# The attention, memory and retention stages of a hybrid layer: a new order of their projections

**Trace summary.** The page is one execution under the profiler, slowest core; times in us unless marked ns, Lnnn a source line. Parts: engine busy times, 40 slices in busy tenths (PEclk is TensorE's granted clock), DMA queues, the critical chain, the costliest instruction groups (busy, mean ns, idle before and its releaser), DMA issues.

```text
span 1379.2 us, 18192 instructions
## 1 busy us (share of the span) xinstructions
PE 1201.7 (87%) x6200; PEld 1008.2 (73%) x6200; DVE 876.3 (64%) x1088; ACT 722.4 (52%) x840; POOL 354.6 (26%) x374
## 2 busy tenths in 40 slices
PE   5679999995499999489982999999999999999993
PEld 4468888894388888378872788887777777777872
DVE  4245555554534443346655888889888888888871
ACT  4234554454433332132221877777777777777761
POOL 0222211100233342201122332233333333332320
PEclk9769999998799999589985999999999999999996
DMA  6101111005512210156524899999999999999971
GB/s 241 67 28 50 39 39 39 9 9 202 180 62 77 85 62 24 36 196 214 202 90 144 309 375 371 365 358 352 359 372 351 362 352 358 363 364 362 357 259 21
DMA packets 60946, 279.34 MB, mean 203 GB/s; under 512 B 15184, under 2 KB 16992, under 8 KB 36320
## 3 DMA queue, kind: packets, MB, share of 16 engines
q1 hardware_dynamic: 51168, 261.85, 50.6%
q0 software_dynamic: 9728, 16.82, 4.9%
HBM read 265.75 MB, written 29.65 MB: 214 GB/s over the span
## 4 chain that ended last, share of the span: by engine, by line
DMA 25%; PE 17%; DVE 8%; issue 5%; ACT 3%; POOL 0%; SPq 0%; DVEq 0%; POOLq 0%; ACTq 0%
DMA weights_raw<-w_gate_dram 23%; PE pair L98 5%; PE pair L99 5%; PE pair L100 5%; DVE expert_l L1704 4%; DVE e_xtl L1920 3%; ACT e_xth L1819 2%; PE pair L1443 1%; PE bank L1478 1%; DMA e_xg<-hn_dram,e_ix 1%; PE pair L1865 0%; DMA e_ident<-ident_dram 0%; ACT expert_h L1700 0%; POOL row_dram L1376 0%; DMA row_ids<-row_dram 0%
## 5 line engine op out<-in xcount | busy, mean ns | idle before, releaser
L1704 DVE TENSOR_TENSOR expert_l<-weights_raw,expert_h 128x2048 fp32r<-128x2048 f32 x192 | 429.1, 2285 | 23.1 <-ACT expert_h L1700 22.8
L1700 ACT ACTIVATE expert_h<-weights_raw 128x2048 fp32r<-128x2048 f32 x192 | 365.9, 1914 | 132.6 <-DMA weights_raw<-w_gate_dram 79.7
L98 PE MATMUL pair<-expert_h,e_xth 128*128 128x512 f32 x512 | 207.1, 404 | 25.5 <-DVE e_xtl L1920 25.4
L100 PE MATMUL pair<-expert_h,e_xtl 128*128 128x512 f32 x512 | 201.6, 394 | 0.0
L99 PE MATMUL pair<-expert_l,e_xth 128*128 128x512 f32 x512 | 201.4, 393 | 0.0
L98 PEld LDWEIGHTS pair<-expert_h,e_xth 128*128 128x128 f32 x512 | 97.2, 190 | 54.4 <-issue 30.2
L1795 POOL DMA_INDIRECT out_dram<-e_y,e_ix_y x32 | 98.8, 3086 | 145.1 <-ACT e_y L1829 144.0
L100 PEld LDWEIGHTS pair<-expert_h,e_xtl 128*128 128x128 f32 x512 | 96.9, 189 | 22.2
L99 PEld LDWEIGHTS pair<-expert_l,e_xth 128*128 128x128 f32 x512 | 97.0, 190 | 18.8
L98 PE MATMUL pair<-expert_h,e_hth 128*128 128x512 f32 x256 | 103.4, 404 | 7.7 <-DVE e_htl L1924 7.7
L99 PE MATMUL pair<-expert_l,e_hth 128*128 128x512 f32 x256 | 101.1, 395 | 0.0
(11 more groups left out here) (282 smaller groups left out, 2354.9 us busy)
## 6 DMA issues: line engine op xcount, KB each, us to landing
weights_raw<-w_gate_dram SPq DMA_DIRECT2D x64, 1024.0 KB, 12.6
weights_raw<-w_up_dram SPq DMA_DIRECT2D x64, 1024.0 KB, 12.8
weights_raw<-w_down_dram SPq DMA_DIRECT2D x64, 1024.0 KB, 13.0
a_raw<-w_in_dram SPq DMA_DIRECT2D x8, 768.0 KB, 10.6
weights_raw<-w_in_dram SPq DMA_DIRECT2D x8, 640.0 KB, 5.8
a_xt<-x_turned_dram SPq DMA_DIRECT2D x8, 512.0 KB, 4.0
a_x<-x_dram SPq DMA_DIRECT2D x8, 512.0 KB, 4.7
b_xt<-x_turned_dram SPq DMA_DIRECT2D x8, 512.0 KB, 3.4
```

The source lines that it names most:

```text
L98: pe.matmul(out, ah, bh, start=first, stop=False, skip_group_check=True)
L100: return pe.matmul(out, al, bh, start=False, stop=last, skip_group_check=True)
L1700: act.activation(self.part(self.h, j), self.part(self.raw, j), ACT.Copy).then_inc(self.hi[j], 1)
L1704: eng.tensor_tensor(self.part(self.l, j), self.part(self.raw, j), self.part(self.h, j).bitcast(F32), ALU.subtract).then_inc(self.lo[j], 1)
```

**Old kernel.**

- median of 3 runs: 1378.19 us (1376.23 to 1381.26)
- profiled execution, its own time: 1381.01 us
- span of its trace: 1379.2 us
- TensorE matmuls busy: 1201.7 us (87%)
- VectorE busy: 876.3 us (64%)
- ScalarE busy: 722.4 us (52%)
- GpSimd busy: 354.6 us (26%)
- mean granted TensorE clock: 0.93

**Reference program.**

```python
xn = rms_norm(x, mix_norm_g)
qa, ka, va, qb, kb, vb, gb, qc = jnp.split(xn @ w_in, splits, axis=-1)
# A: 8 heads, own chunk of 64 and 8 chunks before it, relative bias, q and k normed by head
out_a = merge_heads(chunked_relpos_attention(rms_norm(qa), rms_norm(ka), va, rel_bias))
# B: 4 heads of retention with rotary phase, group norm and gate
qbh, kbh = rotary(qb, positions), rotary(kb, positions) * HEAD_DIM ** -0.5
out_b = silu(gb) * head_group_norm(chunkwise_retention(qbh, kbh, vb), ret_gn_g)
# C: 4 heads of attention into 256 memory rows
mem_n = rms_norm(mem, mem_norm_g)
k, v = jnp.split(mem_n @ w_mem_kv, 2, axis=-1)
out_c = merge_heads(softmax(rms_norm(qc) @ rms_norm(k).T * HEAD_DIM ** -0.5) @ v)
h = x + jnp.concatenate([out_a, out_b, out_c], axis=-1) @ w_out
y = h + hierarchical_moe(rms_norm(h, ffn_norm_g))
```

**Modification.**

- Stage A sums tile 0 first, with tile 1's queries beside it. Tile 1's keys follow, and its values are laid between the transposes of tile 0.
- In the loop over heads, queries and keys are projected two tiles ahead and values one tile ahead. `InTurn` keeps the order of the fills as one list. GpSimd's squares have two buffers, one for queries and one for keys.
- Stage M has no block of its own any more. Its loads, splits, 48 matmuls and the angles of the rotary tables are placed among the heads of tiles 5 to 7 of stage A. Its tiles lie in memory of attention weights that are used no more once tile 7's values are projected.
- Retention's raw weights, all eight strips, are loaded into that memory too, behind the memory weights. They are split in stage B. Tile 0 of stage B is summed strip by strip into three banks instead of bank by bank.

The core of the diff:

```diff
+class InTurn:
+    def __init__(self, c, name, turns, by_dve):
+        self.turns, self.by_dve = turns, by_dve
+        self.full, self.hi, self.lo = c.sem(f"{name}_full"), c.sem(f"{name}_hi"), c.sem(f"{name}_lo")
+    def wait_full(self, eng, t, f):
+        eng.wait_ge(self.full, self.turns.index((t, f)) + 1)
+    def wait_hi(self, eng, t, f):
+        eng.wait_ge(self.hi, self.turns.index((t, f)) + 1)
+    def wait_free(self, eng, t, f):
+        at = self.turns.index((t, f))
+        if f in self.by_dve:
+            eng.wait_ge(self.lo, len([g for _, g in self.turns[:at + 1] if g in self.by_dve]))
+        else:
+            eng.wait_ge(self.hi, at + 1)
+    def wait_before(self, eng, t, f):
+        at = self.turns.index((t, f))
+        if at:
+            self.wait_free(eng, *self.turns[at - 1])
+
...
         Q, K, QT0, V_, KT0, QT1, KT1 = range(7)
         QTS, KTS = (QT0, QT1), (KT0, KT1)
         EARLY = 2
-        pj = Filled(c, "a_pj", 7, [QT0, KT0, QT1, KT1], early=([QT0, QT1, KT0, KT1], [QT0, KT0, QT1, KT1]))
+        FIRST = [(0, QT0), (0, QT1), (0, KT0), (0, KT1), (2, Q)]
+        SLOTS = [None, (1, V_), (1, QT0), (1, KT0), (2, Q), (1, QT1), (1, KT1), (2, K)]
+        def pieces(t, h):
+            if SLOTS[h] is None:
+                return []
+            tile, f = t + SLOTS[h][0], SLOTS[h][1]
+            return [(tile, f)] if tile < NT and (tile, f) not in [(1, V_), (2, Q)] else []
+        pj = InTurn(c, "a_pj", FIRST + [p for t in range(NT) for h in range(AH) for p in pieces(t, h)], QTS + KTS)
         p_full, p_hi = c.sem("a_p_full"), c.sem("a_p_hi")
         BANKS = ((c.bank[1], c.bank[0], c.bank2[2][:, 0:512]), (c.bank2[0][:, 0:512], c.bank2[1][:, 0:512], c.bank2[2][:, 512:1024]))
-        TAKEN = [(0, Q), (0, K), (0, V_), (1, V_), (1, Q), (1, K)]
...
+            load_rows(2)
+            for half in range(2):
+                sp.dma_start(mgk[64 * half:64 * half + 64, :], d["kn_c"].rearrange("(p a) -> p a", a=1)).then_inc(m_const_in, 16)
+            sp.dma_start(pos[:], d["positions"]).then_inc(m_const_in, 16)
+            sp.dma_start(inv[:], d["inv_freq"].partition_broadcast(P)).then_inc(m_const_in, 16)
+            for t in range(3, NT):
+                load_turned(t)
                 load_rows(t)
-                if t >= 2:
-                    store(t - 2)
+                if t >= 4:
+                    store(t - 4)
+            store(NT - 4)
+            for m in range(MT):
+                if m == 0:
+                    sp.wait_ge(ssx_done, NT)
+                else:
+                    sp.wait_ge(mss_done, m)
+                sp.dma_start(mb[:], d["mem"][m * P:(m + 1) * P, :]).then_inc(m_in, 16)
+            store(NT - 3)
+            pj.wait_full(sp, LAST, V_)
+            sp.dma_start(mT[:, 0, :], d["mem_turned"][0]).then_inc(m_turned_in, 16)
+            WM.load(sp, range(KD))
+            sp.wait_ge(m_turned_in, 16)
+            sp.dma_start(mT[:, 1, :], d["mem_turned"][1]).then_inc(m_turned_in, 16)
+            B["load_turned"](sp, 0)
+            B["W"].load(sp, range(KD))
+            B["load_turned"](sp, 1)
...
+            take_early(0, Q)
+            take_early(0, K)
+            take_early(0, V_)
+            split_x(2)
             sum_squares(1)
-            for t, f in TAKEN[:4]:
-                take_early(t, f)
+            take_early(1, Q)
             act.wait_ge(gq8_set, 1)
-            take_early(1, Q)
             take(0, QT0)
+            take_early(1, K)
+            sum_squares(2)
             take(0, QT1)
-            take_early(1, K)
             take(0, KT0)
-            take(0, KT1)
+            take_early(1, V_)
             exps(0)
             exps(1)
+            take(0, KT1)
+            take(2, Q)
             for t in range(NT):
                 for h in range(AH):
                     n = t * AH + h
@@ -444,19 +557,36 @@
                         take(tile, f)
                     if n + 2 < N:
                         exps(n + 2)
-                    if h == 1 and t + 2 < NT:
-                        split_x(t + 2)
-                    if h == 3 and t + 2 < NT:
-                        sum_squares(t + 2)
+                    if h == 2 and t + 3 < NT:
+                        split_x(t + 3)
+                    if h == 3 and t + 3 < NT:
+                        sum_squares(t + 3)
                     if not short:
                         for tile, f in pieces(t, h):
                             take(tile, f)
+                    if t == BEFORE - 1 and h in (4, 6):
+                        mem_squares((4, 6).index(h))
+                    if t == BEFORE and h == 4:
+                        mem_turned(0)
+                    if t == BEFORE and h >= 5:
+                        WM.split_hi(act, h - 5)
+                    if t == LAST and h <= 1:
+                        WM.split_hi(act, 3 + 2 * h)
+                        WM.split_hi(act, 4 + 2 * h)
+                    if t == LAST and h == 2:
+                        WM.split_hi(act, 7)
+                        mem_turned(1)
+                    if t == LAST and h in (3, 5):
+                        mem_take((3, 5).index(h))
+            act.wait_ge(angles, 1)
+            act.activation(B["sin"][:], rest[:, 0], ACT.Sin)
+            act.activation(B["cos"][:], rest[:, 1], ACT.Sin)
...
+            def mem_product(m, k):
+                pe.wait_ge(WM.lo, k + 1)
+                if k == 0:
+                    pe.wait_ge(mt_lo, m + 1)
+                    if m:
+                        pe.wait_ge(kv_taken, m)
+                    else:
+                        pj.wait_free(pe, LAST, KT1)
+                at = slice(k * P, (k + 1) * P)
+                mm = product(pe, PJ[:], (mTh[:, m, at], mTl[:, m, at]), (WM.h[:, k, :], WM.l[:, k, :]), k == 0, k == KD - 1)
+                if k == KD - 1:
+                    mm.then_inc(kv_done, 1)
+            def mem_keys(m):
+                pe.wait_ge(kn_done, m + 1)
+                pe.wait_ge(kv_taken, MT)
+                for p in range(CH // 2):
+                    at = m * CW + p * P
+                    mm = pe.transpose(PJ[:, at:at + P], kn[:, m, p * P:(p + 1) * P], ident[:])
+                mm.then_inc(kt_done, 1)
             for k in range(KD):
+                if k < EARLY:
+                    pe.wait_ge(xt_lo, k + 1)
                 pe.wait_ge(W.lo, k + 1)
-                for t in range(EARLY):
-                    if k == 0:
-                        pe.wait_ge(xt_lo, t + 1)
-                    for j in range(3):
-                        cols = slice(j * AW, (j + 1) * AW)
-                        mm = product(pe, BANKS[t][j][:], (xTh[:, t, k * P:(k + 1) * P], xTl[:, t, k * P:(k + 1) * P]),
-                                     (W.h[:, k, cols], W.l[:, k, cols]), k == 0, k == KD - 1)
-                        if k == KD - 1:
-                            mm.then_inc(p_full, 1)
+                early(0, Q, k)
+                early(0, K, k)
+                early(0, V_, k)
+                for j in {0: (), 1: (0, 1)}.get(k, (k,)):
+                    early(1, Q, j)
+            for k in range(KD):
+                early(1, K, k)
             pe.wait_ge(const_in, CONSTS)
-            for f in pj.order(0):
+            for ks, f in ((range(3), QT0), (range(3, 6), QT1), (range(6, KD), KT0)):
                 fill(0, f)
+                for k in ks:
+                    early(1, V_, k)
             scores(0)
             scores(1)
+            fill(0, KT1)
+            fill(2, Q)
             for t in range(NT):
                 for h in range(AH):
                     n = t * AH + h
@@ -543,9 +706,16 @@
                         scores(n + 2)
                     for tile, f in pieces(t, h):
                         fill(tile, f)
+                    if t == LAST:
+                        for k in {0: (0, 1, 2), 1: (3, 4), 2: (5, 6), 3: (7,)}.get(h, ()):
+                            mem_product(0, k)
+                        for k in {4: range(4), 5: range(4, KD)}.get(h, ()):
+                            mem_product(1, k)
                     if n:
                         values(n - 1)
             values(N - 1)
+            for m in range(MT):
+                mem_keys(m)
...
 
-            for f in (QK, VG, QC):
-                project(0, f)
+            pe.wait_ge(xt_lo, 1)
+            for k in range(KD):
+                pe.wait_ge(W.lo, k + 1)
+                for f in (QK, VG, QC):
+                    mm = part(0, f, k)
+                    if k == KD - 1:
+                        mm.then_inc(pj.full, 1)
+            pe.wait_ge(const_in, CONSTS)
             pe.wait_ge(state0, 1)
...
+def shared(c, d, st, base):
+    nc = c.nc
+    B = {"base": base, "kt": sbuf(nc, st, "c_kt", [P, CH // 2, N_MEM]), "v": sbuf(nc, st, "c_v", [P, MT, CW]),
+         "cos": sbuf(nc, st, "b_cos", [P, NT, HD // 2]), "sin": sbuf(nc, st, "b_sin", [P, NT, HD // 2])}
+    low = nc.sbuf_base
+    sbuf(nc, st, "b_low", [P, KD, BCW])
```

(131 more changed lines are left out.)

306 lines of the change are left out of this document (98 added, 208 removed).

**Predicted.** TensorE was taken to set the pace where the change acts, except in two holes. 1378 less 20 us (start) and net 27 us (38 removed, memory sums returning) gave 1331; likeliest 1335 for lost clock, range 1322 to 1351 us.

**Outcome.** Run time went down by 1.7%.

The changed kernel takes 1355.85 us (1351.42 to 1359.72, 4 runs) against 1379.72 us for the kernel before: a ratio of 0.9826 with a 95% interval of 0.9803 to 0.9849, so 24 us are gained. Its profiled execution took 1354.3 us.

The account below looks back on a forecast made before the run.

Parts of the forecast that it names:

- the hole between attention and retention: From attention's end to retention's first transposes: 67 us shrink to about 28.5 us, which removes 38 us.
- two holes: Behind the first projections (50 to 95 us) and between attention and retention; filling them was the whole forecast gain.
- The start: Behind the first projections, 50 to 95 us: tile 1's sums and tile 2's queries fill tile 0's waits; 20 of 32 us gained.
- lost clock: Whole kernel: some clock is lost again, so the likeliest time is 1335 us instead of the sum of 1331.
- The memory stage's return: Last attention tile, already full: 48 memory matmuls come back as 10.5 us, plus 1 us of transposes.
- its way to slower: Attention heads: memory splits delay exponentials, fill order stalls TensorE; over 0.5 us per head and lower clock, 1386 us; slower 0.02.
- Behind retention: After retention: nothing changes, and the expert stage shifts as a whole.

**Why the prediction was right in direction and wrong in size.**

The prediction said 1335 us, 1322 to 1351; measured are 1355.85 us, against 1379.72 us before. The main cause of the gain is the one it named: the hole between attention and retention closed by 38.8 us. The step that failed is its ground that TensorE sets the pace where the change acts except in two holes, and that reordered and added work therefore costs only TensorE's own time. The attention loop had no term and lost 9.3 us; the memory work had TensorE's 11.5 us and cost 18.7. The start, put at 20 us, gave 15.4. The 4 us that the prediction added to its sum of 1331 for lost clock cover only part of these 9.3, 7.2 and 4.6 us.

**The hole between attention and retention: right, and the main cause of the gain.** The step was that the 67 us from the last attention work to retention's first transposes shrink to 28.5. They went from 66.8 to 28.1 us, 38.8 us less. The memory stage, which started its loads only there, is gone from the stretch: retention's first matmul came 46.5 us after the end of attention and now comes 7.3 us after it. With only this part of the change (the memory stage among the last heads, retention's weights landing early, three banks at retention's start) the stretch is 27.5 us and the kernel takes 1362.66 us instead of 1379.57. The early landing of retention's weights is the smaller share of it: loaded at the start of the retention stage instead, they cost 5.7 us. The three banks were not tested by themselves; from retention's first matmul to its first transposes it was 20.4 us before and 20.8 us after, so no gain shows there. That the total of 28.5 us came out so well is partly luck. The sums of retention's first tile were put at 14 us and took 16.5 us, the first of them at half the clock; the scaling and rotation behind them were put at 7 us, and TensorE waited 4.3 us. The two errors cancel.

**The memory stage's return: right in kind, too small.** The step was 11.5 us in the last attention tile, TensorE's own time for 48 matmuls and the transposes. It came back as 18.7 us in the last two tiles (6.6 and 12.1), and as 18.7 us too with the first tiles and the order of the fills left as they were. Against the kernel with the new order but the memory stage on its own, 13.7 of the 18.7 us are busy time of TensorE and 5.0 us are idle time. The idle time, 6.5 us instead of 1.5, lies in these waits: 1.4 us for split memory weights, 1.4 us for the bank that holds the memory sums, and 3.7 us for steps of the attention heads on VectorE and ScalarE, which were 1.2 us without memory work. The busy time is 2.2 us above the 11.5; the clock was 0.95 in tile 6, and 1.00 there without memory work. With the splits taken out of tile 6 that tile took 26.8 us, as without memory work, but tile 7 took 4.7 us more and the kernel the same 1355.27 us.

**The attention loop: the step that failed.** Tiles 1 to 5 do the same 1061 matmuls in both kernels, but took 179.9 us instead of 170.6. The split of the next x had moved from a head with a long fill (24 matmuls, 5.6 us) to one with a short transpose, and the norm of the keys stood ahead of the low part of the queries in the same head. TensorE then waited 10.3 us for the low parts of queries and keys, against 3.4 us for low parts before. With these two helper steps moved under long fills and nothing else altered, the waits were 3.6 us, the five tiles took 170.7 us, and the kernel took 1344.13 us. That is 11.7 us of the miss, and inside the range that the prediction gave. The prediction named a stall at every head as its way to slower, but laid it on the fixed order of the fills and on the memory splits, and gave it no weight in the sum. With the helpers moved, the same order cost nothing in these tiles. Its 1386 us for that way is not worked out either: 0.5 us for each of 64 heads on top of 1331 make 1363, and the rest was left to a lower clock without a size.

**The start: right in kind, about 4.6 us too large.** The step was 20 us from running tile 0's chain of helpers under tile 1's sums. Tile 0's attention ended 9.8 us earlier, with one long fill of 5.6 us more already done, so 15.4 us. TensorE's waits up to there fell from 20.7 to 9.3 us. From 50 to 95 us the clock rose from 0.54 to 0.81 and the matmuls in the stretch from 97 to 173; between 70 and 80 us TensorE still ran at 0.53. The 15.4 us are not sharp: with the memory part of the change alone, and so with the old order of the start, tile 0's attention also ended 2.8 us earlier, at equal waits of 20.7 us. With the start and the new order of the fills, but the memory stage left as it was, gain and loss together leave 3.7 us (1375.91 us).

**Behind retention:** nothing was expected, and 0.6 us changed.

The terms together, -15.4 + 9.3 + 18.7 - 38.8 - 0.6 = -26.8 us, are the difference of the two spans, 1379.2 and 1352.5 us; the medians differ by 23.9.

**What to carry to other kernels.**

A stage that waits for its own loads behind a barrier can be worth moving into the stage before: here that was 38.8 us for 18.7 us given back. When pieces of work are reordered on a saturated engine, read the lists of the other engines head by head as well: here helpers of 1.2 us cost nothing measurable under fills of 5.6 us, and became waits of up to 1.3 us between short pieces that share one bank. And size work that is moved in by all engines that the loop waits for, not by the busiest one.

**What the runs showed of the hardware.**

VectorE and GpSimd held each other up. In the changed kernel the norm of the heads on VectorE took 2.06 us where GpSimd's squares had started just before, and 1.22 us at 50.72 us, where it started first; at 50.77 us a GpSimd scale of 128x1 that started just behind the norm took 1.23 us, against 0.19 us at 214.30 us, with no norm beside it. Timeline of the changed kernel:

```profile
45.29 1.04 POOL L415 TENSOR_TENSOR a_sq<-a_qk 128x512 f32<-128x512 f32 x1
45.36 2.06 DVE L750 TENSOR_TENSOR a_qkn<-a_qk,a_rh 128x1024 f32<-128x1024 f32 x1 [2.73 <-POOL a_rh L422]
...
50.72 1.22 DVE L750 TENSOR_TENSOR a_qkn<-a_qk,a_rh 128x1024 f32<-128x1024 f32 x1
50.77 1.23 POOL L406 TENSOR_SCALAR a_msx<-a_ssx 128x1 f32<-128x1 f32 x1
```

The one that starts second ends about when the first's time and its own have both passed: 45.29 + 1.04 + 1.22 = 47.55, and it ended at 47.42; 50.72 + 1.22 + 0.19 = 52.13, and it ended at 52.00. The Trainium skill, page "SBUF — State Buffer", section "SBUF: two separate sides", says that for a VectorE instruction with two SBUF inputs and a GpSimd one that reads SBUF, the port pair which the two share is an exclusive lock held for a whole instruction; these rows agree.

The granted clock was 0.50 from 334.5 to 338.6 us, where TensorE had next to nothing to do (0.02 us busy of 4.1), and was back during retention's first sums: a matmul of 512 columns started every 0.43 us at 339.15 us and every 0.23 us from 344.46 us on. The Trainium skill, page "TensorE: Matmul & The Clock Gate", section "What's actually happening", says that "the default state is throttled, and activity releases the throttle"; the trace agrees. So even the shortened stretch pays for part of its sums at 1.2 GHz.
